# An encoder layer on eight cores: grid attention in query tiles of 8 rows by 16 columns, tokens reordered on chip

## The chip, the cores and the metric

The kernel runs on the 8 cores of one Trainium2 chip. Each core works on 10240 tokens of its own, with no traffic between cores. The metric is the device time of the slowest core in microseconds. A core has five engines with a queue each: TensorE (PE, with its weight loads PEld), VectorE (DVE), ScalarE (ACT), GpSimd (POOL) and SyncE (SP), and 16 DMA engines that all queues share.

## What is computed

One encoder layer on 10 sequences of 8192 tokens, width 1024. Tokens of a sequence stand in a grid of 128 rows by 64 columns. Cut to what matters:

```python
h = rms_norm(x, g_pre) * (1 + scale) + shift          # shift, scale, gate from c (per sequence)
qa, ka, va, za, qb, kb, vb, zb, ga, gb = split(h @ w_in)
# (A) neighbourhood attention, 8 heads of 64: each query sees 8 rows x 16 columns of the grid
#     around it (clipped at the sequence's first and last row and at the grid's sides),
#     with a learned bias by row and column distance
oa = neighbourhood_attention(qa, ka, va, na_rpb) * silu(za)
# (B) sliding window |t-s| <= 128, 8 query heads on 2 key heads, ALiBi, a sink per head
ob = sliding_window_attention(qb, kb, vb, sw_sink) * silu(zb)
merged = sigmoid(ga) * (oa @ w_pa) + sigmoid(gb) * (ob @ w_pb)
y = x + gate * rms_norm(merged @ w_out, g_post)
```

## The kernel before

A core treats its tokens in 20 blocks of 512 (8 grid rows) and, for keys, 256 tokens of halo on either side. `work_order` writes one list of items for the whole run by hand, and each engine walks through that list and takes what is its own. So the order on every engine is fixed, and an engine waits in order for semaphores.

*Items.* `X`, `NS`, `NC`: load 128 tokens, their sum of squares and their scaling (ACT, L571 and L577; POOL computes 1/rms between the two, L856 and L859). `T`: transposes to hT (TensorE L410, then ACT L588, which applies scale and shift). The fills `KA KB VB VA QA QB Z G P Y` are projections: each accumulates 8 (P: 4) matmuls of 512 columns in one of 4 PSUM banks (`NMM`), and may start when the bank's fill of four earlier is emptied. KA, KB, QA, QB, Z, G are read by ACT (L593 to L612), VA, VB, Z, P, Y by DVE. `m12` holds the two products of P, which POOL adds into mT (L886). `turn` transposes the gated attention output of a tile of 128 tokens (L419, eight transposes; DVE copies them to oT, L800). For Y, ACT squares (L622) and DVE multiplies by the gate row GG (L786), POOL computes the norm, DVE adds the residual (L795), and POOL writes y (L902).

*Attention.* For each tile of 128 tokens (2 grid rows) there are 5 grid steps (6 at a sequence's edge) against key tiles of 128 tokens, and 3 sliding-window steps. A step: TensorE makes the scores of 8 heads in S (L439: eight matmuls of 128 columns with 64-row stationary tiles; L444: two of 512), ACT takes exp into PT (L629), DVE multiplies by a table (L663; with a flag L660), which has the bias and the mask, and TensorE adds values into OB (L466: eight of 65 columns). S is single, PT has three buffers, and values lag two steps behind scores (`LAG`). After a tile's last step DVE divides (L675 to L690), POOL multiplies by silu(z) (L882). Between steps, projections are put as fills: Z of block k, H (G and P) of k-1, T, KA, VA and so on of k+2, QA and QB of k+1, Y of k-1. QA, QB and oT have two buffers, KA and VA a ring of 12 tiles.

*Weights.* POOL's queue converts all weights to bf16 in DRAM at the start (L813): KA, KVB, VA, QA, QB first, the others (`late_convs`) after the norm of block 0's last tile. SP streams them in units to three buffers of wbuf (L917). Before the first block the modulation is computed from w_ada (L480, L489), and the tables from `rpbx` and `cst` (ACT L548 and L551, DVE L701 to L715).

*Start.* The list begins with norms, T and key and value projections of the half block -1 and blocks 0 and 1, with QA and QB of block 0 between, then the tables, then block 0.

Of the kernel before, what the change touches and what calls it, by code (L numbers as in the profile page):

```python
# [6 lines left out]
F32 = mybir.dt.float32  # L7
# [7 lines left out]
RING = 12  # L15
# [5 lines left out]
NPT = 3  # L21
NMM = 4
LAG = 2
NXR = 3
HEAD_ORDER = [0, 2, 4, 6, 1, 3, 5, 7]

T_M3, T_DM2, T_M1, T_0, T_P1, T_DP2, T_P3, T_IM2, T_IP2 = range(9)
NTN = 9
SM_SSQ, SM_RSTD, SM_MH, SM_ES, SM_F, SM_OMF, SM_Y, SM_RD = 0, 4, 8, 9, 17, 25, 33, 41


def na_steps(i):


    bi, b = i % 16, i // 16
    f, omf = SM_F + b, SM_OMF + b
    if bi == 0:
        return [(-2, ("flag", T_IM2, omf)), (-1, ("flag", T_M1, omf)), (0, ("TN", T_0)), (1, ("TN", T_P1)),
                (2, ("full", T_IP2, T_DP2, f)), (3, ("flag", T_P3, f))]
    if bi == 1:  # L40
        return [(-2, ("flag", T_IM2, omf)), (-1, ("TN", T_M1)), (0, ("TN", T_0)), (1, ("TN", T_P1)),
                (2, ("full", T_IP2, T_DP2, f))]
    if bi == 15:
        return [(-3, ("flag", T_M3, f + 1)), (-2, ("full", T_IM2, T_DM2, f + 1)), (-1, ("TN", T_M1)), (0, ("TN", T_0)),
                (1, ("flag", T_P1, omf + 1)), (2, ("flag", T_IP2, omf + 1))]
    if bi == 14:
        return [(-2, ("full", T_IM2, T_DM2, f + 1)), (-1, ("TN", T_M1)), (0, ("TN", T_0)), (1, ("TN", T_P1)),
                (2, ("flag", T_IP2, omf + 1))]
    return [(-2, ("TN", T_IM2)), (-1, ("TN", T_M1)), (0, ("TN", T_0)), (1, ("TN", T_P1)), (2, ("TN", T_IP2))]


def sw_steps(i):
    bi, b = i % 16, i // 16
    out = [(o, ("TS", o + 1)) for o in (-1, 0, 1)]
    if bi == 0:
        out[0] = (-1, ("sflag", 0, SM_OMF + b))
    if bi == 15:
        out[2] = (1, ("sflag", 2, SM_OMF + b + 1))
    return out


def steps(i, kind):
    return na_steps(i) if kind == 0 else sw_steps(i)


def kv_items(k, n_tb):

    nt = 4 if 0 <= k < n_tb else 2
    return ([("T", k, j) for j in range(4)], [("KA", k, mc) for mc in range(4)] + [("KB", k), ("VB", k)]
            + [("VA", k, t) for t in range(nt)])  # L70


def q_items(k):
    return [("QA", k, mc) for mc in range(4)] + [("QB", k, mc) for mc in range(4)]

# [12 lines left out]
def weight(item):  # L88
    return {"P": 0.5, "T": 0.35, "turn": 0.35}.get(item[0], 1.0)


def work_order(n_tb):


    order = []
    for k in (-1, 0, 1):
        nt = 2 if k == -1 else 4
        order += [("X", k, t) for t in range(min(nt, 2))]
        for t in range(nt):
            order += [("NS", k, t), ("NC", k, t)]  # L100
            if t + 2 < nt:
                order.append(("X", k, t + 2))
        tr, kv = kv_items(k, n_tb)
        order += tr + kv
        if k == 0:
            order += q_items(0)
    order.append(("tables",))
    nt2 = {k: (0 if k + 2 > n_tb else 2 if k + 2 == n_tb else 4) for k in range(n_tb)}
    order += [("X", 2, 0), ("X", 2, 1)]
    lagging = []  # L110
    later = []

    def value_step():
        k, t, kind, jo = lagging.pop(0)
        order.append(("pv", k, t, kind, jo))
        if jo == len(steps(4 * k + t, kind)) - 1:
            order.append(("fin", k, t, kind))
            if kind == 1:
                later.append([3, ("turn", k, t)])

    for k in range(n_tb):
# [8 lines left out]
        for j in range(4):  # L130
            fills += tr[j:j + 1] + ys[2 * j:2 * j + 2]
# [10 lines left out]
        for si, s in enumerate(st):  # L142
# [10 lines left out]
            for w in later:  # L153
                w[0] -= 1
# [904 lines left out]
```

## Time and profile before

| | |
|---|---|
| median of 3 runs | 2868.82 us (2863.87 to 2872.68) |
| profiled execution, span of the slowest core | 2866.3 us (cores 2841.0 to 2866.3) |
| PE busy | 2641.0 us, 92% |
| DVE, ACT, POOL busy | 1402.9 us (49%), 1464.8 us (51%), 703.8 us (25%) |
| median span of each die | 2855.7 and 2852.3 us |

The page gives busy times of the engines over the whole span, and a strip of 40 slices with busy tenths. TensorE's strip reads 3753799999999999999999999999999999999987: slices are 72 us, so the first five, 360 us, are a stretch of another kind. A group of instructions stands on a line with its operation, tiles, count, busy time and mean time; behind the bar comes the engine's idle time ahead of it, and who ended it.

### The profile page before, as it was taken

What the parts mean: (1) busy time and instruction counts of PE and PEld (TensorE: products, weight loads), DVE (VectorE), ACT (ScalarE), POOL (GpSimd) and SP (SyncE); (2) the same over time, 40 slices, a digit from 0 to 9 for tenths busy, and PEclk for the clock granted to TensorE, in tenths of its full rate; (3) what the DMA queues carried; (4) which work ended last, traced back from release to release, by engine and by line L of the source; (5) the groups of instructions that cost most, each with busy time, mean ns of one, the idle gap of its engine ahead of it and who ended that gap; (6) DMA issues with size and microseconds to landing.
All of it is one profiled execution on the core that took longest, in us unless ns stands there. A gap on an engine that the chain in (4) does not pass through costs nothing.

```text
span 2866.3 us, 60454 instructions; the slowest of 8 cores (2841.0 to 2866.3 us)
## 1 busy us (share of the span) xinstructions
PE 2641.0 (92%) x20464; PEld 1314.9 (46%) x20464; DVE 1402.9 (49%) x2417; ACT 1464.8 (51%) x2182; POOL 703.8 (25%) x1023
## 2 busy tenths in 40 slices
PE   3753799999999999999999999999999999999987
PEld 3521344444444444444444444444444444454533
DVE  0000655555555545555554455654554555555662
ACT  0123655555555555555555554555555555555532
POOL 1031122222232222222232222222222222222232
PEclk9976999999999999999999999999999999999989
DMA  9899346455556555554555555555555545554544
GB/s 159 233 165 143 119 137 201 149 175 157 166 165 189 186 150 187 160 168 151 191 176 167 177 159 170 157 180 157 179 176 157 183 148 192 161 164 141 171 147 132
DMA packets 303270, 476.05 MB, mean 166 GB/s; under 512 B 44136, under 2 KB 247016, under 8 KB 281984
## 3 DMA queue, kind: packets, MB, share of 16 engines
q1 hardware_dynamic: 226112, 329.04, 36.9%
q0 software_dynamic: 64768, 99.10, 14.5%
q10 hardware_dynamic: 12096, 44.05, 4.9%
q8 instruction: 178, 2.92, 0.4%
q14 instruction: 116, 0.95, 0.1%
HBM read 445.37 MB, written 57.18 MB: 175 GB/s over the span
## 4 chain that ended last, share of the span: by engine, by line
PE 78%; DMA 9%; issue 5%; POOL 3%; DVE 2%; ACT 2%; SPq 1%; DVEq 0%; POOLq 0%; ACTq 0%
PE MM L398 33%; PE MM L390 19%; PE MM L524 10%; DMA y<-xr 6%; PE OB L466 5%; PE S L439 4%; PE S L444 2%; DMA hT<-w_ada 2%; PE OB L480 1%; PE MM L419 1%; PE MM L510 1%; DMA xs<-xe 1%; POOL win_bf L813 1%; DVE xr L795 1%; PE MM L410 1%
## 5 line engine op out<-in xcount | busy, mean ns | idle before, releaser
L398 PE MATMUL MM<-hT,wbuf 128*128 128x512 bf16 (+1 forms) x4720 | 1118.3, 381 | 11.6 <-ACT hT L588 10.4
L629 ACT ACTIVATE PT<-S 128x1024 bf16<-128x1024 f32 x650 | 664.9, 1023 | 286.1 <-PE S L439 143.9
L398 PEld LDWEIGHTS MM<-hT,wbuf 128*128 128x128 bf16 x4720 | 425.6, 99 | 482.1 <-issue 46.5
L612 ACT ACTIVATE th<-MM 128x512 f32<-128x512 f32 x480 | 286.7, 597 | 474.0 <-PE MM L398 351.4
L663 DVE TENSOR_TENSOR PT<-PT,TN 128x1024 bf16<-128x1024 bf16 x350 | 277.1, 792 | 392.6 <-ACT PT L629 390.0
L390 PE MATMUL MM<-wbuf,hT 128*128 128x512 bf16 x1952 | 462.8, 381 | 0.6 <-DVE VA L759 0.6
L886 POOL TENSOR_TENSOR mT<-m 128x512 bf16<-128x512 f32 x160 | 214.6, 1341 | 569.4 <-DVE m L776 568.3
L882 POOL TENSOR_TENSOR oab<-otmp,sz 128x256 bf16<-128x256 f32 x320 | 218.2, 703 | 429.5 <-DVE otmp L690 428.6
L663 DVE TENSOR_TENSOR PT<-PT,TS 128x1024 bf16<-128x1024 bf16 x230 | 189.3, 823 | 258.8 <-ACT PT L629 258.6
L524 PE MATMUL MM<-oT,wbuf 128*128 128x512 bf16 x1280 | 315.3, 380 | 0.0
L390 PE MATMUL MM<-wbuf,mT 128*128 128x512 bf16 x1280 | 305.0, 382 | 5.9 <-POOL mT L886 5.9
L390 PEld LDWEIGHTS MM<-wbuf,hT 128*128 128x128 bf16 x1952 | 173.7, 98 | 195.2 <-issue 11.3
L776 DVE SCALAR_TENSOR_TENSOR m<-th,MM 128x512 f32<-128x512 f32 x320 | 213.0, 683 | 99.9 <-PE MM L524 99.8
L466 PEld LDWEIGHTS OB<-VA,PT 128*128 128x128 bf16 x3280 | 152.6, 98 | 128.1 <-issue 43.1
L466 PE MATMUL OB<-VA,PT 128*128 128x65 bf16 x3280 | 168.1, 194 | 32.2 <-DVE otmp L690 21.2
L390 PEld LDWEIGHTS MM<-wbuf,mT 128*128 128x128 bf16 x1280 | 115.9, 98 | 133.4 <-issue 17.1
L588 ACT ACTIVATE hT<-MM,mod 128x512 bf16<-128x512 bf16 (+1 forms) x176 | 123.2, 765 | 95.3 <-PE MM L410 95.3
L767 DVE SCALAR_TENSOR_TENSOR sz<-th,MM 128x512 bf16<-128x512 f32 x160 | 109.9, 687 | 119.1 <-ACT th L612 97.0
L439 PE MATMUL S<-QA,KA 64*128 64x128 bf16 x3280 | 163.7, 219 | 4.0 <-ACT PT L629 3.8
L439 PEld LDWEIGHTS S<-QA,KA 64*128 64x128 bf16 x3280 | 93.0, 94 | 161.5 <-issue 158.2
L856 POOL TENSOR_SCALAR small<-small 128x1 f32<-128x1 f32 x84 | 17.4, 208 | 603.2 <-ACT xn L571 603.2
L524 PEld LDWEIGHTS MM<-oT,wbuf 128*128 128x128 bf16 x1280 | 109.3, 98 | 116.5 <-issue 8.8
(75 smaller groups left out, 2128.3 us busy)
## 6 DMA issues: line engine op xcount, KB each, us to landing
wbuf<-win_bf SPq DMA_DIRECT2D x164, 1024.0 KB, 5.6
wbuf<-win_bf SPq DMA_DIRECT2D x160, 768.0 KB, 5.8
xs<-xe ACTq DMA_DIRECT2D x84, 512.0 KB, 4.7
xr<-xe POOLq DMA_DIRECT2D x80, 512.0 KB, 5.5
y<-xr POOLq DMA_DIRECT2D x80, 512.0 KB, 6.0
hT<-w_ada SPq DMA_DIRECT2D x12, 1024.0 KB, 12.5
wbuf<-win_bf SPq DMA_DIRECT2D x22, 512.0 KB, 8.7
win_bf<-w_in POOLq DMA_DIRECT2D x5, 1024.0 KB, 28.6
```

The costliest lines, as they stand in the source:

```text
L390: m = e.matmul(bank[:, 0:n], lhsT=src[:, kc, t * 128:(t + 1) * 128], rhs=wbuf[:, ws, kc, c0:c0 + n], start=(kc == 0), stop=(kc == 7))
L398: m = e.matmul(bank[:, 0:ntok], lhsT=wbuf[:, ws, kc, c0:c0 + 128], rhs=src[:, kc, 0:ntok], start=(kc == 0), stop=(kc == 7))
L439: m = e.matmul(sc[:, c:c + 128], lhsT=KA[hf * 64:(hf + 1) * 64, ks, hh, :], rhs=QA[hf * 64:(hf + 1) * 64, hb, hh, t * 128:(t + 1) * 128], ...
L466: m = e.matmul(OB[hf][:, hh * 65:(hh + 1) * 65], lhsT=PT[:, n % NPT, c:c + 128], rhs=rhs, start=(jo == 0 and hh == 0), stop=(jo == len(st) ...
L524: m = e.matmul(bank[:, :], lhsT=wbuf[:, ws, pi * 4 + c, 256:384], rhs=oT[:, k % 2, pi * 4 + c, :], start=(c == 0), stop=(c == 3))
L588: e.activation(out=hT[:, k % 3, kc, 0:nt * 128], in_=bank[:, kc2 * 512:kc2 * 512 + nt * 128], func=AF.Identity, scale=mod[:, 0, kc, s:s + ...
L612: e.activation(out=th[:, i % 2, :], in_=bank[:, :], func=AF.Tanh, scale=0.5).then_inc(s_th, 1)
L629: e.activation(out=PT[:, n % NPT, :], in_=S[:, :], func=AF.Exp).then_inc(s_exp, 1)
L663: e.tensor_tensor(out=pt, in0=pt, in1=table, op=ALU.mult).then_inc(s_p, 1)
L776: e.scalar_tensor_tensor(out=m12[:, pi, :], in0=th[:, i % 2, :], scalar=1.0, in1=bank[:, :], op0=ALU.add, op1=ALU.mult).then_inc(s_m, 1)
L882: e.tensor_tensor(out=dst, in0=tv, in1=zz, op=ALU.mult).then_inc(s_oab, 1)
L886: e.tensor_tensor(out=mT[:, fc, :], in0=m12[:, 0, :], in1=m12[:, 1, :], op=ALU.add).then_inc(s_mT, 1)
```

## The change

Keys and queries of the grid attention get other tiles. Key blocks (index j, 0 to 20) are 512 tokens that begin 4 rows ahead of the query block, so queries of block k see exactly key blocks k and k+1. Inside a key block there are four key tiles of 8 rows by 16 columns; query tiles of 8 rows by 16 columns lie half a tile off them. A grid step is (block, four heads x, key tile and block y): 4 score matmuls of 192 or 256 queries and 8 value matmuls, two output units at a time. There are 16 of them in a block, and 12 sliding-window steps as before.

- ACT writes hT in another order of tokens inside each row (`T`), KA and QA are reordered in their copies (QA in two copies). VA takes its stationary tile from hT with a step of four. POOL gathers the Z tokens of the grid tiles in a new tile `hZ` (`hz` items, 8 copies a block), and Z of the next block waits for them. The grid output is turned back by scattered DVE copies; the mT add on POOL puts tokens in row order again.
- QA, QB and oT have one buffer. QB moves to its own block, QA of k+1 stays the last fill of block k, not before the grid steps of k are over; KA and VA have two blocks.
- `turn` has four transposes, for one kind: five tile pieces of the grid are turned as four, one after the other, and four of the sliding window.
- In blocks that touch a possible sequence edge (k % 4 is 0 or 3) half the grid steps blend their table: four DVE operations instead of one; the others have a flag product.
- At the start the list has norms of blocks 0 and 1, T and projections of both, QA of block 0, then `hz` of block 0. `late_convs` comes after the norm of block 1's last tile and has QB's eight conversions in it. The tables need 4 loads instead of 7; `cst` grows from 1280 to 2496 columns and lies in xr.

The core of the diff:

```diff
+GROUPS = ((0, 3), (1, 5), (3, 7), (5, 8))
+def na_steps(k):
+    return [(k, 0, hh, y) for hh in range(2) for y in range(8)]
+def sw_steps(k):
+    return [(k, 1, t, y) for t in range(4) for y in range(3)]
...
+        if more:
+            late = four("KA", k + 2) + four("VA", k + 2) + four("QA", k + 1)
+            for i in range(6):
+                fills += late[2 * i:2 * i + 2] + [("hz", k + 1, i)]
...
+            return not (f[0] in ("KA", "QA") and si < n_na - 1 or f[0] == "VA" and si < n_na + LAG)
...
-    QA = sb("QA", [128, 2, 4, 512], BF16)
+    QA = sb("QA", [128, 4, 512], BF16)
...
+        def query_features(item, ws, c0):
...
+            if k % 3 < 2:
+                for kc in range(8):
+                    m = e.matmul(bank[:, :], lhsT=wbuf[:, ws, kc, c0:c0 + 128], rhs=hT[:, kc, o:o + 512],
+                                 start=(kc == 0), stop=(kc == 7))
+            else:
+                for a in (0, 256):
+                    for kc in range(8):
+                        m = e.matmul(bank[:, a:a + 256], lhsT=wbuf[:, ws, kc, c0:c0 + 128],
+                                     rhs=block_tokens(k, kc, a, a + 256), start=(kc == 0), stop=(kc == 7))
...
+            if kind == 0 and x == 0 and y == 0:
+                e.wait_ge(s_QA, 8 * (k + 1))
+                e.wait_ge(s_KA, 4 * (k + 2))
...
+                b, g = y // 2, y % 2
+                lo, hi = GROUPS[b]
+                for hp in range(2):
+                    for hf in range(2):
+                        c = hf * 512 + hp * 256
+                        m = e.matmul(S[:, c:c + 64 * (hi - lo)],
+                                     lhsT=KA[hf * 64:(hf + 1) * 64, (k + g) % 2, 2 * x + hp, b * 128:(b + 1) * 128],
+                                     rhs=QA[hf * 64:(hf + 1) * 64, 2 * x + hp, 64 * lo:64 * hi],
+                                     start=(hp == 0), stop=(hp == 1), skip_group_check=True)
...
+                if item[2] == 0:
+                    if t == 0:
+                        e.wait_ge(s_hZ, 8 * (k + 1))
+                    rows(item, lambda kc: query_tile(kc, t), unit_of_work(item))
...
+                for s in range(2):
+                    e.mul(out=to[:, s], in_=of[:, s], mul=0.125).then_inc(s_QA, 1)
...
+                    for i, h in enumerate((2 * t - 1, 2 * t) if t else (0, 7)):
+                        e.tensor_copy(out=to[:, :, h % 2, :, :, h // 2], in_=of[:, :, i, :, :]).then_inc(s_oT, 1)
...
-                if k == 0 and t == 3:
+                if k == 1 and t == 3:
                     late_convs()
...
+                if part == 0:
+                    e.tensor_copy(out=dst[:, :, 1, 1:4], in_=src[:, :, 0, 1:4]).then_inc(s_hZ, 1)
+                elif part == 1:
+                    e.tensor_copy(out=dst[:, :, 0, 1:4], in_=src[:, :, 1, 0:3]).then_inc(s_hZ, 1)
+                else:
+                    e.tensor_copy(out=dst[:, :, 0, 0], in_=src[:, :, 0, 0]).then_inc(s_hZ, 1)
+                    e.tensor_copy(out=dst[:, :, 1, 0], in_=src[:, :, 1, 3]).then_inc(s_hZ, 1)
...
+                m = [m12[:, i, :].rearrange("p (r c b) -> p r b c", c=16, b=4) for i in range(2)]
+                e.tensor_tensor(out=mT[:, fc, :].rearrange("p (r b c) -> p r b c", b=4, c=16), in0=m[0], in1=m[1],
+                                op=ALU.add).then_inc(s_mT, 1)
```

By the new list the stretch of fills, steps and turns around a block's end is, for block 9: `G 8:7, P 8:7, step, T 11:0, Y 8:0:0, values, turn 1, turn 2, turn 3, turn 0, Y 8:0:1, ...` and later `Y 8:3:1, KA 11 (4), VA 11 (4), QA 10 (4)` with seven steps and six hz items among them, then the first scores of block 10, Z 10:0:0.

## Rows read from the trace of the kernel before

**Rows 1.** The page's first line: span of the slowest core.
```profile
span 2866.3 us, 60454 instructions; the slowest of 8 cores (2841.0 to 2866.3 us)
```

**Rows 2.** Windows: stretch, busy us of each engine (instructions), granted PE clock, DMA share, GB/s.
```profile
1000.00:1500.00 500.00, 493.86 (x3912) 240.83 (x3912) 269.84 (x465) 279.52 (x414) 127.83 (x186) 1.00 0.53 169
```

**Rows 3.** Timeline of SP: first and last load of GG (start, duration).
```profile
367.25 0.38 SPq L950 DMA_DIRECT2D GG<-ggd  x1
...
2427.75 0.38 SPq L950 DMA_DIRECT2D GG<-ggd  x1
```

**Rows 4.** Timeline of TensorE in block 19: start, duration, what, count.
```profile
2736.38 0.61 PE L419 MATMUL MM<-idb,oab 128*128 128x128 bf16 x8
2736.92 0.40 PE L439 MATMUL S<-QA,KA 64*128 64x128 bf16 x8
2737.25 1.90 PE L398 MATMUL MM<-hT,wbuf 128*128 128x512 bf16 x8
2738.99 0.41 PE L466 MATMUL OB<-VA,PT 128*128 128x65 bf16 x8
2739.24 1.02 PE L524 MATMUL MM<-oT,wbuf 128*128 128x512 bf16 x4
2740.19 0.39 PE L444 MATMUL S<-QB,KB 64*128 64x512 bf16 x2
...
2750.49 0.41 PE L466 MATMUL OB<-VB,PT 128*128 128x65 bf16 x8
2750.83 0.40 PE L439 MATMUL S<-QA,KA 64*128 64x128 bf16 x8
```

**Rows 5.** Groups by line: shapes, count | busy us, mean ns | idle before, releasers.
```profile
L629 ACT ACTIVATE PT<-S 128x1024 bf16<-128x1024 f32 x650 | 664.9, 1023 | 286.1 <-PE S L439 143.9 <-PE S L444 140.7 <-issue 0.3
L466 PE MATMUL OB<-VA,PT 128*128 128x65 bf16 x3280 | 168.1, 194 | 32.2 <-DVE otmp L690 21.2 <-DVE PT L660 10.9
L660 DVE SCALAR_TENSOR_TENSOR PT<-PT,small,TN 128x1024 bf16<-128x1024 bf16 x40 | 52.2, 1306 | 57.1 <-ACT PT L629 56.8 <-DVE TS L715 0.3
```

**Rows 6.** Groups by line, each shape apart: copies, squares, products, adds.
```profile
L886 POOL TENSOR_TENSOR mT<-m 128x512 bf16<-128x512 f32 x160 | 214.6, 1341 | 569.4 <-DVE m L776 568.3
L786 DVE TENSOR_TENSOR t<-MM,GG 128x512 f32<-128x512 f32 x160 | 109.8, 690 | 87.1 <-ACT oT L622 81.2 <-DVE xr L795 0.5
L622 ACT ACTIVATE oT<-MM 128x512 bf16<-128x512 f32 x160 | 96.1, 601 | 109.6 <-PE MM L390 106.8 <-POOL small L896 2.6
L800 DVE COPY oT<-MM 128x1024 bf16<-128x1024 bf16 x80 | 55.0, 687 | 31.1 <-PE MM L419 31.1
L600 ACT CAST KA<-MM 128x256 bf16<-128x256 f32 x8 | 3.0, 372 | 6.5 <-PE MM L398 6.3 <-issue 0.2
```

**Rows 7.** Waits: us in total, times, longest us.
```profile
POOL xr L835 <- DMA y<-xr: 211.7, 49, 7.1
...
PE OB L466 <- DVE otmp L690: 33.5, 28, 4.3
```

**Rows 8.** Timelines of TensorE, then POOL, 100 to 330 us (idle time before in brackets).
```profile
183.82 13.97 PE L398 MATMUL MM<-hT,wbuf 128*128 128x512 bf16 x64 [1.19 <-DMA wbuf<-win_bf]
256.34 3.55 PE L410 MATMUL MM<-idb,xn 128*128 128x128 bf16 x32 [58.55 <-ACT xn L577]
...
300.30 0.60 PE L466 MATMUL OB<-VA,PT 128*128 128x65 bf16 x8 [10.85 <-DVE PT L660]
...
154.32 3.47 POOL L813 DMA_DIRECT2D win_bf<-w_in  x4
...
232.05 1.72 POOL L813 DMA_DIRECT2D win_bf<-w_out  x2 [5.16 <-issue]
```

**Rows 9.** Timeline of TensorE, 0 to 105 us; DMA queue shares, 150 to 340 us.
```profile
60.09 41.10 PE L480 MATMUL OB<-TNB,hT 128*128 128x8 f32 x192 [7.61 <-DMA hT<-w_ada]
...
q0 software_dynamic: 29536, 11.54, 62.2%
```

More of the change, by code:

```diff
@@ L85, in out_items, with norm_items, four @@
     return [("Y", k, t, half) for t in range(4) for half in range(2)]
-def weight(item):
-    return {"P": 0.5, "T": 0.35, "turn": 0.35}.get(item[0], 1.0)
+def norm_items(j):
+    out = [("X", j, 0), ("X", j, 1)]
+    for t in range(4):
+        out += [("NS", j, t), ("NC", j, t)]
+        if t + 2 < 4:
+            out.append(("X", j, t + 2))
+    return out
+def four(what, k):
+    return [(what, k, i) for i in range(4)]
 def work_order(n_tb):
     order = []
[L96 to L106, printed above, removed]
+    order += norm_items(0) + four("T", 0) + norm_items(1) + four("KA", 0) + four("VA", 0) + [("KB", 0), ("VB", 0)]
+    order += four("T", 1) + four("KA", 1) + four("VA", 1) + [("KB", 1), ("VB", 1)] + four("QA", 0)
+    order += [("hz", 0, i) for i in range(6)]
@@ L107, in work_order @@
     order.append(("tables",))
-    nt2 = {k: (0 if k + 2 > n_tb else 2 if k + 2 == n_tb else 4) for k in range(n_tb)}
     order += [("X", 2, 0), ("X", 2, 1)]
     lagging = []
-    later = []
-    def value_step():
[L114 to L119, printed above, removed]
-    for k in range(n_tb):
-        st = [(k, t, kind, jo) for t in range(4) for kind in range(2) for jo in range(len(steps(4 * k + t, kind)))]
-        fills = [("Z", k, zi, t) for zi in range(2) for t in range(4)]
+    turns = []
@@ L147, in work_order @@
             half = (done + goal) / 2
-            while fills and done + weight(fills[0]) / 2 < half:
+            while fills and done + weight(fills[0]) / 2 < half and ready(fills[0], si):
                 done += weight(fills[0])
@@ L152, in work_order @@
                 value_step()
-            for w in later:
+            for w in turns:
                 w[0] -= 1
-            while later and later[0][0] <= 0:
-                order.append(later.pop(0)[1])
-            while fills and done + weight(fills[0]) / 2 < goal:
+            turns_go()
+            while fills and done + weight(fills[0]) / 2 < goal and ready(fills[0], si):
                 done += weight(fills[0])
@@ L162, in work_order @@
         value_step()
-    order += [w[1] for w in later]
+    order += [w[1] for w in turns]
     order += h_items(n_tb - 1) + out_items(n_tb - 1)
@@ L807, in dve_prog @@
                 tables()
-                made[0] = 0
     def pool_prog(e):
```

872 lines of the change are left out of this document (527 added, 345 removed).

## Prediction, made before the changed kernel ran

> **What bounds the kernel now.** I read the window view first: in the middle of the run TensorE is busy 493.9 of 500 us, so it is the bound there and nothing else is near it (DVE 269.8, ScalarE 279.5, POOL 127.8) [rows 2]. The modulated-gate row of `GG` is fetched once in four blocks of 512 tokens; first and last fetch are 2060.5 us and 16 blocks apart, so a block takes 128.8 us [rows 3]. Then the timeline of TensorE, for the pace of its pieces, taken from start to start, since matmuls overlap at their ends [rows 4]: a fill of eight 512-column matmuls 1.74 us (2737.25 to 2738.99), one step's scores 0.33 us, its values 0.25 us ahead of a fill and 0.34 us ahead of scores, eight transposes 0.54 us. Last the start-up, since the steady part is only some nine tenths of the span. There TensorE stands still from the end of the Q projections (183.82 + 13.97) to 256.34, for xn of the third block [rows 8]. xn waits for its 1/rms, which POOL computes, and POOL is busy handing out the late weight conversions from 154.32 to 233.8 [rows 8]. The first values follow at 300.30 [rows 8]. All terms are made against the profiled execution, 2866.3 us [rows 1]; the median of the three timed runs is 2868.8, so 2.5 us are added at the end.
>
> **1. Fewer grid steps (TensorE).** Now there are 3280 value matmuls of the grid attention, 8 a step, so 410 steps [rows 5], 20.5 a block. After the change a block has 2 groups of 4 heads x 8 (4 key tiles x 2 key blocks) = 16 steps, 320 in all. 90 steps fall away at 0.33 + 0.25 to 0.34; with 0.27 for the values, as most have a fill behind them, 0.60 us each: **-54 us** (52 to 60). Of the 320 left, values stay 8 matmuls of 65 columns. Scores become 4 matmuls of 192 or 256 columns, two at a time on the two halves of the array: 2 x 224 = 448 columns in a row against 4 x 128 = 512. The sliding step's scores, two 512-column matmuls side by side, show the same 0.39 us as the eight of 128 columns (0.40) [rows 4], so it is the columns that count. 64 columns fewer at the pace of a fill (1.74 / 4096 = 0.425 ns a column) are 27 ns: **-8.5 us** (0 to -15). ScalarE loses 90 exponentials of 1023 ns and DVE as many products [rows 5]; neither sets the end, so this counts as nothing.
>
> **2. What TensorE gets on top.** Query blocks now straddle two key blocks, and the ring of hT has three: for k % 3 = 2 (6 of 20 blocks) they wrap around its end, and the 24 fills of QA, QB and G take 16 matmuls of 256 columns in place of 8 of 512. The columns are the same; 1152 extra starts at 3 to 10 ns (no row has such a stream at full clock; the lower end is what a 512-column matmul shows over its columns at 2.4 GHz, 217.5 - 213.3 ns): **+5 us** (3 to 12). `turn` becomes 8 groups of 4 transposes instead of 4 of 8; half of 0.54 plus a start-up share of 0.04 each: **+6 us** (0 to 12). VA reads its stationary tile from hT at a step of four elements. Its 672 weight loads lie beside 217 ns of streaming; now a load takes about 0.1 us of that, so it would have to double before it costs anything: nothing (if it does not fit, 100 ns x 672 = 67 us; I take that only as a tail).
>
> **3. A wait at each block boundary.** QA and QB lose their second buffer. QB goes to the head of its own block and stays hidden; QA of block k+1 may be written only when the grid steps of k are over, and is the last fill of block k. The next instruction on TensorE is the first score of k+1, which waits for the last of the two ScalarE copies that reorder that fill. A 256-column copy takes 372 ns [rows 6]; two and their signals 0.9 us. Behind that score in TensorE's queue stand the Z fills and the value step of the old block, so nothing fills the hole: 19 x 0.95 = **+18 us** (0.9 to 1.8 us each, the upper end if the strided PSUM read halves ScalarE's pace: 17 to 34).
>
> **4. Four turns in a row.** The grid's tiles 1, 2, 3 and the edge tile are turned together, between Y(0,0) and Y(0,1), and there are 4 PSUM banks. In order of fills: T, Y00, turn, turn, turn, turn, Y01. The fourth turn needs the bank of Y00, which is square (601 ns) and then product (690 ns) away [rows 6], 1.7 us with 0.4 for signals; TensorE has a value step and three turns meanwhile, 0.3 + 3 x 0.27 = 1.1 us. A hole of 0.6. Y01 then needs the bank of the first turn, whose evacuation is two scattered DVE copies of 256 elements, some 0.35 us each (a quarter of the 687 ns copy of 1024 is 0.17, and the cast of 1024 in one go hides the fixed part; 0.17 to 0.45). They end at 1.7 + 0.7 + 0.1 = 2.5 us, TensorE is there at 1.7 + 0.27: 0.5 us more. That is 1.1 us, and somewhat more where DVE is in a 0.7 us product: **+22 us** for 20 blocks (0 to 40).
>
> **5. POOL.** New are the `hz` copies, 4096 elements a block per partition. No row has a copy on POOL; the nearest is its add, 1341 ns for 512 elements, 2.6 ns an element [rows 6]; with one operand instead of two it may be half. So 5.3 to 10.7 us a block; I take 10.7. The mT add now reads with a step of 16 bytes. The engine is idle for three quarters of the time [rows 2], so what matters is where they stand: Z of the next block waits for all eight copies. Between the last output tile and that Z, TensorE has 11 fills and 7 steps, 11 x 1.74 + 7 x 0.6 = 23.3 us. POOL has the copies (10.7), six gate products (128x256, half the add's size, so 0.7 us each, 4.2), and what it is late: it waits for the previous y to land before it loads xr, up to 7.1 us [rows 7]. That is 22.0 us: covered, barely: **0**. After QA the same reckoning with the last gate pair ahead of the last three copies (2.0 + 1.34 us) ends about 1 us before Z needs it. For the strided mT read the rows say nothing of steps: a DVE product that follows needs m12 free one fill pair later, 3.5 us, so both 1.34 and twice that are covered, and only the last add ahead of the last Y fills is bare, +0.7 us at most.
> The Trainium skill (GPSIMD Engine Reference, Performance pitfalls for Q7 kernels) says that POOL's reads at a step of more than 8 bytes cost about half as much again. By it the adds would take 2.0 us and POOL 5.4 us more a block, away from the boundary; the sum would move by 0.7 us. No run here shows it yet.
>
> **6. DVE in edge blocks.** 10 of 20 blocks touch a possible sequence edge. Half of their grid steps take a product with a flag (now 1306 ns [rows 5]), half four smaller operations in place of one, some 2 us. That is 16 us more a block at 16 steps x about 1.65 against 0.7, for 10 blocks; the old kernel had 60 such steps. DVE goes from 54% to some 65% in these. A step is 4.2 us long, so the product stays ahead of its value step; I give half a microsecond a block for values that wait for an output bank: **+5 us** (0 to 20). Those waits are 33.5 us in all now [rows 7].
>
> **7. Start-up.** The conversions move behind the norms of both first blocks, so the hole for xn (58.55 us before 256.34 [rows 8]) goes. But the first Z now needs the first `hz`, and that stands behind the conversions in POOL's queue, and the eight QB conversions (8192 of the small packets) join them. Price of those: 29536 packets of that queue took 62.2% of 190 us, 4.0 ns a packet over the 16 engines, so +33 us for 8192 [rows 9]. Start of the conversions: the same 8192 packets leave the first 90 us, where TensorE waited for w_ada until 60.09 [rows 9] although its own 192 later matmuls run through in 41 us; I take 12 us of gain there (0 to 20). Norms of the second block follow at once, so the conversions begin near 154 - 12 - 4 = 138, POOL is free 80 + 33 us later at 251, hz ends near 262. Without the gain, 277. The old kernel had three scores and three Z fills done when its values began at 300.30, so its start counts as 294. The new one has less behind it: half a key block and QB, 36864 columns and 16 transposes, 16 us. 262 + 16 - 294 = -16, without the gain -1. **-12 us** (-40, if the queue drains faster once the early loads are gone, to +20).
>
> **Sum.** 2866.3 - 54 - 8.5 + 5 + 6 + 18 + 22 + 0 + 5 - 12 = 2847.8, plus 2.5 and rounded: **2850 us**. Its own range with the small ends is 2815 to 2880.
>
> **Rivals.** (a) *The holes are covered.* The turns find their banks free, QA is drained in the shade, and the start gains 40 us: 2850 - 22 - 9 - 28 - 5 = 2786. For it: DVE and ScalarE idle almost half the time [rows 2]. Against: both holes follow from the order of the queue, not from load.
> (b) *POOL becomes late at the boundary; slower.* The margin in step 5 is about 1 us. If y lands later than 7.1 us twice in a row, or the copies cost more than 2.6 ns an element because of their runs of eight, Z waits. From 23.3 us of POOL work in that stretch each further microsecond costs 19. At 26.3 us it is 3 x 19 = 57: 2907. For it: 211.7 us of POOL's waiting is for y to land [rows 7], and gates, hz, norms, res stand in one queue. Against: the add is a two-operand instruction and most likely overprices the copy.
> (c) *The change doesn't do what it says*: the time of a grid step is no longer 0.6 but 0.7 to 0.75 us, because units alternate between two output banks inside a step and each first matmul waits for the division just before. 320 x 0.12 = 38: 2888, slower by 0.7%. For it: the waits for an output bank that there are now reach 4.3 us [rows 7]; against: a division is now one reciprocal and one product, and a whole step passes before the bank is needed.
>
> **Chances.** Forecast 0.5, (a) 0.25, (b) 0.15, (c) 0.1. A measurement here tells 0.3% from no change (8.6 us). The forecast's own share splits 0.35 faster, 0.09 within, 0.06 slower; (a) is faster; of (b) and (c) 0.03 is within and 0.22 slower: faster 0.60, same 0.12, slower 0.28. The range takes in (a) nearly whole and (b) to its working: 2782 to 2905.
>
> **What would show it.** 560 exponentials instead of 650 and 2560 + 1280 grid matmuls. The block period in the distance of GG fetches: 128.8 now; by this account 3.1 us less for the steps, and 0.25 + 0.3 + 0.9 + 1.1 + 0.25 more for parts 2, 3, 4 and 6, so 128.5; 126 to 127 would be (a), 131.5 (b). TensorE's waits for the QA copies about 0.9 us, 19 times; for the bank of a turn about 1 us, 20 times; for hZ none beyond the first. In the start-up the hole ends with POOL's hz near 262. The prediction is wrong if Z waits for hZ in every block, if the first Z stands beyond 290, or if weight loads of VA show beside idle TensorE.

## The result, and the profile after the change

The changed kernel takes 3081.66 us in the median of four runs (3019.22 to 3293.61), against 2868.9 us of the kernel before on the same chip (four runs, 2863.87 to 2872.68). In two of the four runs all cores of one die had a lower granted clock (0.82 to 0.90) than the others, which lengthened them; they, and such runs of the experiments, are left out below. The two others, 3019.22 and 3023.52 us, give a ratio of **1.0535** (95% interval 1.0513 to 1.0558): 5.4% slower. I had forecast 2850 with a range up to 2905.

From the page of the changed kernel: the span, the busy times, two strips of 40 slices (75 us each), and four groups of its fifth part (count | busy us, mean ns | idle before, releaser).

```profile
span 3021.9 us, 58678 instructions; the slowest of 8 cores (2986.2 to 3021.9 us)
PE 2657.6 (88%) x18856; PEld 1380.0 (46%) x18856; DVE 1531.5 (51%) x2803; ACT 1343.3 (44%) x2188; POOL 939.0 (31%) x1183
...
PE   3757989898999999898989999998989898999977
...
PEclk9978999999999999999999999999989999999989
...
L789 ACT ACTIVATE PT<-S 128x1024 bf16<-128x1024 f32 (+1 forms) x560 | 538.6, 962 | 427.9 <-PE S L569 296.2
...
L1131 POOL TENSOR_TENSOR mT<-m 128x512 bf16<-128x512 f32 x160 | 339.5, 2122 | 406.6 <-DVE m L993 406.4
L499 PE MATMUL MM<-wbuf,mT 128*128 128x512 bf16 x1280 | 337.2, 412 | 74.9 <-POOL mT L1131 61.6
...
L1107 POOL TENSOR_TENSOR oabS<-otmp,sz 128x256 bf16<-128x256 f32 x160 | 106.0, 682 | 246.5 <-DVE otmp L870 245.6
```

The change did what it says: 560 exponentials of 0.96 us stand where 650 were [rows 5], and TensorE has 18856 instructions instead of 20464. Yet its busy time has grown from 2641.0 to 2657.6 us: fewer instructions, and some of them slower, as the timeline below shows. And it is no longer busy throughout; 8s have come into its strip. The mT add has gone from 1341 ns [rows 6] to 2122.

The window that answers to [rows 2] (PE, PEld, DVE, ACT, POOL busy, granted clock, DMA share, GB/s), one more of the same view behind it:

```profile
1000.00:1500.00 500.00, 463.76 (x3448) 245.40 (x3447) 270.41 (x494) 239.37 (x387) 156.45 (x194) 0.96 0.49 154
...
2000.00:2500.00 500.00, 457.69 (x3260) 231.11 (x3259) 270.63 (x488) 233.90 (x378) 159.66 (x192) 0.95 0.49 153
```

The timeline of SP, first and last fetch of GG:

```profile
336.72 0.32 SPq L1195 DMA_DIRECT2D GG<-ggd  x1
...
2556.08 0.38 SPq L1195 DMA_DIRECT2D GG<-ggd  x1
```

TensorE idles 36 to 42 us in 500 where it idled 6, at a granted clock of 0.95 to 0.96 of 2.4 GHz where it had 1.00. The fetches are 2219.4 us apart, so a block takes 138.7 us instead of 128.8. That splits the 155.6 us between the two profiled executions: the start is 30.5 us shorter (336.72 against 367.25 [rows 3]), the 16 blocks between the fetches are 158.9 us longer, and what follows the last fetch is 27.3 us longer (465.8 against 438.6). Start and end are parted only roughly by this: the first fetch comes while block 0's last fills run in the kernel before, and 9 us behind block 1's first score (327.60) in the changed one.

What TensorE waited for, by the view of waits (us in total, times, longest us), and POOL's longest wait for a transfer:

```profile
PE MM L542 <- POOL oabS L1107: 110.4, 29, 9.7
PE MM L499 <- POOL mT L1131: 61.6, 20, 3.7
...
PE MM L499 <- POOL hZ L1124: 39.9, 1, 39.9
PE S L562 <- ACT QA L748: 22.2, 20, 1.1
PE MM L542 <- DVE t L1003: 15.1, 19, 1.3
PE MM L499 <- DVE oT L1021: 13.3, 18, 0.8
...
POOL xr L1060 <- DMA y<-xr: 228.0, 52, 9.6
```

The two largest are waits that I had not priced: the turns of the sliding window wait for POOL's gate products, and in every block the first Y fill waits for the last mT add. One block of TensorE's timeline shows both (start, duration; in brackets the idle time before):

```profile
1094.24 0.62 PE L532 MATMUL MM<-idb,xn 128*128 128x128 bf16 x8
1097.75 3.45 PE L499 MATMUL MM<-wbuf,mT 128*128 128x512 bf16 x8 [2.89 <-POOL mT L1131]
...
1103.10 0.38 PE L542 MATMUL MM<-idb,oabN 128*128 128x128 bf16 x4 [0.98 <-DVE t L1003]
1104.25 3.49 PE L499 MATMUL MM<-wbuf,mT 128*128 128x512 bf16 x8 [0.76 <-DVE oT L1021]
...
1108.48 1.89 PE L499 MATMUL MM<-wbuf,mT 128*128 128x512 bf16 x8
...
1139.22 0.58 PE L542 MATMUL MM<-idb,oabS 128*128 128x128 bf16 x4 [6.21 <-POOL oabS L1107]
1139.59 3.04 PE L499 MATMUL MM<-wbuf,hT 128*128 128x512 bf16 x8
...
1156.37 0.34 PE L562 MATMUL S<-QA,KA 64*128 64x192 bf16 x4 [1.11 <-ACT QA L748]
1156.71 1.89 PE L499 MATMUL MM<-wbuf,hZ 128*128 128x512 bf16 x8
```

and POOL's timeline beside it:

```profile
1117.51 0.60 POOL L1060 DMA_DIRECT2D xr<-xe  x1 [3.08 <-DMA y<-xr]
...
1118.66 1.30 POOL L1107 TENSOR_TENSOR oabS<-otmp,sz 128x256 bf16<-128x256 f32 x2
...
1124.88 0.62 POOL L1060 DMA_DIRECT2D xr<-xe  x1 [3.48 <-DMA y<-xr]
...
1135.68 0.61 POOL L1060 DMA_DIRECT2D xr<-xe  x1 [8.58 <-DMA y<-xr]
...
1136.83 0.89 POOL L1119 COPY hZ<-hT 128x768 bf16<-128x768 bf16 x1
1137.68 1.29 POOL L1107 TENSOR_TENSOR oabS<-otmp,sz 128x256 bf16<-128x256 f32 x2
```

POOL does nothing in the 8.6 us before 1135.68: it stands in its queue at the load of the next `xr`, until a written `y` has landed. The gate products stand behind, and the turn on TensorE waits until they end at 1138.97. Behind the waits of 2.89 and 6.21 us a fill takes 3.0 to 3.5 us for eight matmuls, and so does the one behind the two bank waits (0.98 and 0.76) that follow the first; undisturbed ones show 1.89, and so does the one behind the 1.11 us wait for QA. The windows of the first and the last of these fills (columns as above) have TensorE busy throughout, the first at a granted clock of 0.51, which is the lower level, 1.2 GHz, the last at 1.00:

```profile
1097.75:1101.00 3.25, 3.25 (x8) 1.13 (x9) 0.19 (x1) 0.00 (x0) 0.00 (x0) 0.51 0.13 55
...
1156.40:1160.50 4.10, 4.10 (x29) 1.82 (x30) 1.31 (x3) 1.41 (x2) 0.00 (x0) 1.00 0.59 240
```

The accounts of a block close. Idle time in the windows from 500 to 2500 us is 160.6 us in 2000, so 11.1 us of a 138.7 us block; before it was 28.7, so 1.9 of 128.8. The waits named give 5.0 (oabS, without the last block's 10 us), 3.1 (mT), 1.4 (banks of the turns) and 1.1 (QA), in all 10.6. Idle time thus explains +9.2 of the +9.9. The steps that fell away and the small extras of steps 1 and 2 should give -2.6, so some 3 us a block are left for fills at the slower pace behind the holes. The timeline has them: in the 15 blocks from 540 to 2530 us the fill behind every mT wait (2.9 to 3.7 us), behind every long oabS wait (3.4 to 9.7 us) and behind five of the bank waits takes 2.9 to 3.6 us, 3.5 us a block above 1.89. The fills behind the QA waits take 1.89 in every block. The mT fills average 416 ns a matmul in 1000 to 2000 us where before they averaged 379.

### The profile page after: what moved, and what is told of

Its sections match the earlier page's. It is cut to its first block, busy times and chain, and to the rows that moved or that the text cites. A ratio compares the mean times of both kernels' runs of the same rounds, so it can differ in the third digit from the quotient of the medians.

```text
span 3021.9 us, 58678 instructions; the slowest of 8 cores (2986.2 to 3021.9 us)
## 1 busy us (share of the span) xinstructions
PE 2657.6 (88%) x18856; PEld 1380.0 (46%) x18856; DVE 1531.5 (51%) x2803; ACT 1343.3 (44%) x2188; POOL 939.0 (31%) x1183
## 4 chain that ended last, share of the span: by engine, by line
PE 67%; DMA 14%; issue 7%; POOL 5%; DVE 3%; ACT 2%; SPq 0%; DVEq 0%; POOLq 0%; ACTq 0%
PE MM L516 19%; PE MM L499 17%; DMA y<-xr 12%; PE MM L521 9%; PE MM L675 8%; PE S L562 3%; PE OB L597 3%; DMA hT<-w_ada 2%; POOL mT L1131 1%; PE MM L506 1%; PE OB L621 1%; PE S L569 1%; POOL win_bf L1034 1%; PE MM L652 1%; POOL oabS L1107 1%
## 5 line engine op out<-in xcount | busy, mean ns | idle before, releaser
L789 ACT ACTIVATE PT<-S 128x1024 bf16<-128x1024 f32 (+1 forms) x560 | 538.6, 962 | 427.9 <-PE S L569 296.2
L516 PE MATMUL MM<-hT,wbuf 128*128 128x512 bf16 x2688 | 640.0, 382 | 1.9 <-DMA wbuf<-win_bf 1.9
L1131 POOL TENSOR_TENSOR mT<-m 128x512 bf16<-128x512 f32 x160 | 339.5, 2122 | 406.6 <-DVE m L993 406.4
L499 PE MATMUL MM<-wbuf,mT 128*128 128x512 bf16 x1280 | 337.2, 412 | 74.9 <-POOL mT L1131 61.6
L499 PE MATMUL MM<-wbuf,hT 128*128 128x512 bf16 x1312 | 342.7, 409 | 11.2 <-ACT KA L754 11.2
L521 PE MATMUL MM<-hT,wbuf 128*128 128x256 bf16 x2304 | 275.6, 273 | 0.0
L850 DVE TENSOR_TENSOR PT<-PT,TN 128x768 bf16<-128x768 bf16 (+1 forms) x160 | 133.1, 832 | 201.5 <-ACT PT L789 201.5
L506 PE MATMUL MM<-hT,wbuf 128*128 128x512 bf16 x840 | 201.7, 389 | 11.4 <-ACT hT L739 11.4
L777 ACT ACTIVATE ysq<-MM 128x512 bf16<-128x512 f32 x160 | 96.5, 603 | 245.6 <-PE MM L499 239.7
L499 PE MATMUL MM<-wbuf,hZ 128*128 128x512 bf16 x640 | 153.7, 383 | 40.1 <-POOL hZ L1124 39.9
L1107 POOL TENSOR_TENSOR oabS<-otmp,sz 128x256 bf16<-128x256 f32 x160 | 106.0, 682 | 246.5 <-DVE otmp L870 245.6
L1003 DVE TENSOR_TENSOR t<-MM,GG 128x512 f32<-128x512 f32 x160 | 110.2, 690 | 132.3 <-ACT ysq L777 126.8
```

The lines of the kernel that those rows point to most:

```text
L499: m = e.matmul(bank[:, :], lhsT=lhs(kc), rhs=wbuf[:, ws, kc, :], start=(kc == 0), stop=(kc == 7))
L506: m = e.matmul(bank[:, :], lhsT=wbuf[:, ws, kc, c0:c0 + 128], rhs=hT[:, kc, o:o + 512], start=(kc == 0), stop=(kc == 7))
L516: m = e.matmul(bank[:, :], lhsT=wbuf[:, ws, kc, c0:c0 + 128], rhs=hT[:, kc, o:o + 512], start=(kc == 0), stop=(kc == 7))
L521: m = e.matmul(bank[:, a:a + 256], lhsT=wbuf[:, ws, kc, c0:c0 + 128], rhs=block_tokens(k, kc, a, a + 256), start=(kc == 0), stop=(kc == 7))
L789: e.activation(out=pt, in_=sc, func=AF.Exp).then_inc(s_exp, 1)
L850: e.tensor_tensor(out=pt, in0=pt, in1=table, op=ALU.mult).then_inc(s_p, 1)
```

## The experiments

My theory after this reading: POOL waits for y to land, the sliding turns are only two steps behind their tile's last values, and so that wait reaches TensorE; the last P and the first Y have nothing between them any more. The rival: POOL simply has too much work (hZ copies and dearer adds).

The experiments ran on three chips. The kernel before took 2871.7 us there beside e1 to e4 (median of nine), 2876.6 beside e5 to e8 (a single run) and 2867.1 beside e9 to e12 (median of five), so a difference between these groups, or to the changed kernel, is sure to some 8 us only. e5, e11 and e12 rest on one run each.

**e1: four buffers for `xr` in place of three.** POOL's work stays; only the wait for y goes.

```diff
-NXR = 3
+NXR = 4
```

> The changed kernel with four xr buffers instead of three, nothing else. Its POOL waits 228.0 us for y to land before it loads xr again (52 times, longest 9.6), and the gate products of the sliding window queue behind that, so TensorE waits 110.4 us for them (29 times) and reruns its next microseconds at a lower granted clock. If y's landing is the cause: POOL's wait for y falls below 40 us, TensorE's wait on the sliding gates below 30 us, the time by 100 to 150 us to 2875 to 2925. Rival, POOL has too much work of its own (hz copies 117 us, mT adds 339.5 us): the waits for y fall as well, but TensorE still waits for the gates, 80 us or more, and the time falls by less than 40 us.

2905.79 and 2892.87 us, ratio to the kernel before 1.0096 (1.0042 to 1.015), so some 122 us gained. POOL no longer waits for y at the load of xr (0.6 us of other waits are left there, where 228.0 us were for y). Waits of TensorE:

```profile
PE MM L499 <- POOL mT L1131: 62.1, 20, 3.7
...
PE MM L542 <- POOL oabS L1107: 12.7, 10, 5.8
```

The wait for the gates falls from 110.4 to 12.7 us with POOL's work unchanged. POOL's load is not the cause; waiting for the transfer is.

**e2: the sliding turn four steps behind instead of two.** The wait for y stays; TensorE asks later.

```diff
-            turns.append([2, ("turn", k, 1, x)])
+            turns.append([4, ("turn", k, 1, x)])
```

> The changed kernel with the turn of a sliding-window tile put four steps behind its last value step instead of two, nothing else. If it is the distance between gate and turn that was too short for a POOL that is late by up to 9.6 us: two steps more are some 8 us, TensorE's wait for the sliding gates falls from 110.4 to below 40 us although POOL's wait for y stays at 200 us or more, and the time falls by 70 to 120 us. If POOL is late for good, the same wait turns up at the next thing that needs POOL (the first Z, the last turns), and the time falls by less than 30 us.

2884.78 to 2890.32 us, ratio 1.0058 (1.0028 to 1.0087): 133 us gained by one digit. POOL waits as long as ever, and TensorE hardly at all (11.2 of the 11.5 us are the last block's):

```profile
POOL xr L1060 <- DMA y<-xr: 241.6, 53, 8.9
...
PE MM L542 <- POOL oabS L1107: 11.5, 2, 11.2
```

So the wait for y costs nothing by itself; it costs because the turn stands so near. 99 us of waiting gone gave 133 us: the granted clock in the middle rises from 0.96 to 0.98.

**e3: the mT add in the order it has in the kernel before**, without the reordering of tokens (which the output then lacks).

```diff
-                m = [m12[:, i, :].rearrange("p (r c b) -> p r b c", c=16, b=4) for i in range(2)]
-                e.tensor_tensor(out=mT[:, fc, :].rearrange("p (r b c) -> p r b c", b=4, c=16), in0=m[0], in1=m[1],
-                                op=ALU.add).then_inc(s_mT, 1)
+                e.tensor_tensor(out=mT[:, fc, :], in0=m12[:, 0, :], in1=m12[:, 1, :], op=ALU.add).then_inc(s_mT, 1)
```

> The changed kernel with the sum into mT written in the order in which it is read, so the tokens are not put back in row order (this part of the computation is left out, and the output rows are permuted). The add should fall from 2122 to about 1340 ns. If the step of the read is what costs TensorE its 61.6 us wait for mT (20 times): the wait falls by 20 x 0.8 = 16 us to about 45 us and the time by 20 to 40 us, with the clock that comes back. If the wait came from POOL being late with other things ahead of the add, it does not move. The rest of the wait would then be the place: the first Y now stands directly behind the last P, with one transposition fill between.

2988.97 and 2990.09 us, ratio 1.0408 (1.0378 to 1.0438), some 32 us gained. The add, and TensorE's wait for it:

```profile
L1130 POOL TENSOR_TENSOR mT<-m 128x512 bf16<-128x512 f32 x160 | 203.3, 1270 | 484.5 <-DVE m L993 484.3 <-issue 0.2
```
```profile
PE MM L499 <- POOL mT L1130: 42.0, 20, 2.6
```

The step in the read costs 0.85 us an add (2122 against 1270), one of which a block is bare. But 42 of the 62 us of waiting stay without it. The stride is the smaller part; the position is the larger.

**e11: the kernel before, with the four QA fills moved from behind P to ahead of it**, so that Y stands behind P as it does after the change.

```diff
         fills = [("Z", k, zi, t) for zi in range(2) for t in range(4)]
+        qs = q_items(k + 1) if k < n_tb - 1 else []
+        fills += qs[0:4]
...
-        fills += qs[0:4]
```

> The kernel before with its four QA fills moved from between the last P and the first Y to ahead of G and P: the order around Y that the change has, with everything else old. If four fills of 1.74 us there are what hid the way P, product, add, Y: TensorE's wait for mT goes from 5.9 us (2 times) to some 30 to 45 us (20 times 1.5 to 2.2, since the old add takes 1.34 us instead of 2.12), and with the cold stretch behind each hole the time rises by 40 to 90 us to 2910 to 2960. If the change's wait comes from its strided add alone, the old kernel does not mind: within 10 us of 2870.

2918.93 us, 52 us slower than the kernel before on that chip (2867.1; its five runs lie 46 to 55 us below), with nothing else of the change in it.

```profile
PE MM L390 <- POOL mT L886: 42.3, 20, 3.3
```

The kernel before waited there twice, 5.9 us in all. So 36 us of new waiting cost about 52 us. The same position costs the old kernel and the new one the same 42 us of waiting when the add is in order.

**e5: e2, and the sliding half of Z moved between P and Y**, to give the add its cover back.

```diff
-        fills += four("QB", k) + z_items(k, 1)
+        fills += four("QB", k)
         if k > 0:
             fills += h_items(k - 1)
+        fills += z_items(k, 1)
+        if k > 0:
             ys = out_items(k - 1)
```

> As the version with the turn four steps behind, and the four Z fills of the sliding window moved from ahead of the G and P fills to between the last P and the first T and Y (four fills, 7 us). Theory: TensorE's wait of 61.6 us for mT (20 times, 3.1 us each) is there because the first Y stands directly behind the last P, 0.7 us of product and 2.1 us of add away; seven us of other fills cover it. Then the wait for mT goes to under 5 us, and each hole's cold stretch behind it goes too (two fills at twice the time): 60 + some 30 us, so 2790 to 2820 against 2888. Rival, POOL reaches the add late for other reasons: the wait moves to under half only, and the time by less than 30 us.

2765.54 us: 119 to 125 under e2, where 2790 to 2820 was expected: the gain was under-forecast. The wait for the adds is gone (3.5 us, once), and the waits for the turns' banks with it, since the four turns now stand two and two with fills between them. A block takes 125.05 us by the fetches of GG against 131.1 in e2; the removed waits are 3.1 and 1.3 us of these 6.1, and the rest, 1.7 us, fits the fills that no longer run at the slower pace (window 1000 to 1500: 494.06 us busy at 1.00 against 477.40 at 0.98).

**e6: e2, and two buffers for QA again**, its fills at the head of the late ones.

```diff
-            late = four("KA", k + 2) + four("VA", k + 2) + four("QA", k + 1)
+            late = four("QA", k + 1) + four("KA", k + 2) + four("VA", k + 2)
...
-    QA = sb("QA", [128, 4, 512], BF16)
+    QA = sb("QA", [128, 2, 4, 512], BF16)
...
+                if what == "QA" and item[2] == 0:
+                    e.wait_ge(s_hT, C.hT["T", k + 1, 3])
```

> As the version with the turn four steps behind, with QA given back its second buffer and put ahead of KA and VA in the last fills of a block. Step 3 of the prediction priced the single QA buffer at 18 us; the trace has 22.2 us of waits for it (20 times). They should go to 0, and nothing else, so 2860 to 2872 against 2888; a hole of 1.1 us alone should not cost clock. Rival: the wait passes on to VA's copies ahead of the first values or to KA, and the time stays within 0.3% of 2888.

2861.16 and 2862.76 us, 26 us under e2. The wait for QA is gone (1.0 us, once, is left). The single QA buffer cost 22.2 us of waiting, which step 3 had priced at 18. The other 4 us are not the slower pace, since the fills behind these waits take 1.89 us; they lie within what two chips differ by.

**e7: e2, and the mT add with its reads in order and its writes at a step of 32 bytes.**

```diff
-                m = [m12[:, i, :].rearrange("p (r c b) -> p r b c", c=16, b=4) for i in range(2)]
-                e.tensor_tensor(out=mT[:, fc, :].rearrange("p (r b c) -> p r b c", b=4, c=16), in0=m[0], in1=m[1],
+                m = [m12[:, i, :].rearrange("p (r c b) -> p r c b", c=16, b=4) for i in range(2)]
+                e.tensor_tensor(out=mT[:, fc, :].rearrange("p (r b c) -> p r c b", b=4, c=16), in0=m[0], in1=m[1],
```

> As the version with the turn four steps behind, but the add into mT reads m12 in order and writes mT with the step (16 elements, 32 bytes), so it does the same reordering. If POOL's cost is in reads at a step of 16 bytes, the add returns from 2122 to about 1340 ns, TensorE's wait for mT falls from 61.6 to some 42 us (as in the run without the reordering, 42.0), and the time by 20 to 30 us to 2858 to 2868. If a step costs the same on either side, the add stays above 2000 ns and nothing moves.

A miss: 2886.23 and 2895.83 us, no better than e2, and the add is dearer than with stepped reads:

```profile
L1131 POOL TENSOR_TENSOR mT<-m 128x512 bf16<-128x512 f32 x160 | 387.1, 2419 | 382.9 <-DVE m L993 382.7 <-issue 0.2
```

**e8: e5, e6 and e7 together, and at most one turn behind a step.**

```diff
-            while turns and turns[0][0] <= 0 and not any(f[0] == "P" and f[1] < turns[0][1][1] for f in fills):
+            if turns and turns[0][0] <= 0 and not any(f[0] == "P" and f[1] < turns[0][1][1] for f in fills):
```

> All repairs of the order together: turn four steps behind, Z between the last P and T, two QA buffers ahead of KA, the add that writes with the step, and at most one turn after each step instead of four grid turns in a row. Step 4 of the prediction priced the four turns at 22 us; the trace has 28.4 us of such waits. If the account of holes is right, the only idle time left on TensorE in the steady part is that of the kernel before, and the gain of the fewer steps (62 us) is seen: 2770 to 2800, and a block period of 125 to 126.5 us. If the period stays above 128.8, the steps themselves are worth less than I took them for.

2732.45 and 2747.2 us, where 2770 to 2800 was expected, and a block in 123.1 us, where 125 to 126.5 was. That is 26 us under e5, as much as the second QA buffer gave in e6, so no gain is left that would be the single turns' own: e5 already had no wait for their banks. With the cover restored, TensorE waits for an add of 2.4 us once in the whole run (3.7 us).

**e9: e8 with the add as in the change** (stepped reads).

> All repairs of the order as before (turn four steps behind, Z between last P and T, two QA buffers ahead of KA, one turn a step), but with the add into mT reading at the step as the changed kernel does, since writing at the step proved dearer (2400 to 2419 ns against 2122). The add has four Z fills of cover, so 0.3 us more or less an add should not reach TensorE: 2730 to 2745, the same as with the write step (2732 and 2747). If POOL was still on the path somewhere: 10 us or more faster than that.

2732.5 us median of 4 (2729.66 to 2738.08), ratio to the kernel before **0.9535** (0.9514 to 0.9556), faster than both kernels. The 289 us under the changed kernel are, within 8 us, the sum of the steps: 133 for the turn (e2), 122 for the cover of the add and the banks (e5), 26 for QA (e6). A window of it, and all that TensorE still waits for above 10 us:

```profile
1500.00:2000.00 500.00, 500.00 (x3774) 262.71 (x3772) 321.69 (x558) 267.05 (x435) 180.28 (x227) 1.00 0.55 178
```
```profile
PE OB L623 <- DMA hT<-w_ada: 48.4, 3, 39.1
PE MM L501 <- POOL hZ L1128: 45.2, 2, 44.9
PE MM L501 <- ACT KA L758: 12.9, 1, 12.9
PE MM L544 <- POOL oabS L1111: 10.7, 1, 10.7
```

All four stand in the start or the last block.

**e12: e9 with the sliding turn two steps behind again**, so the one digit undone in the best version.

> The version with all repairs except that the sliding turn is again two steps behind its tile's last values. If two steps are too few for a POOL that waits for y to land, the wait for the sliding gates is back at 60 to 110 us with its cold stretches, 2800 to 2870. If the other repairs have made POOL punctual enough, within 15 us of the version with four steps (2730 to 2745).

2861.43 us, 129 us over e9, on the same chip. It is nearly the price between e2 and the changed kernel (133).

```profile
PE MM L544 <- POOL oabS L1111: 102.2, 32, 6.4
```

**e4: the kernel before, with the late conversions behind the norms of block 1**, for the start alone.

```diff
-                if k == 0 and t == 3:
+                if k == 1 and t == 3:
```

> The kernel before with the one line moved that the change moved in its start: the late weight conversions come after the norm of block 1's last tile instead of block 0's. The 58.5 us hole for xn of block 1 should go, and the first values start earlier than 300.3 us. If the start-up gain of the changed kernel (first GG load 336.7 instead of 367.3 us) comes from this move: 20 to 35 us faster, 2835 to 2850. If it comes from having less work ahead of the first block: under 8 us, as the conversions then end later and the first blocks wait for their weights.

2861.34 us median of 6, ratio 0.9965 (0.9952 to 0.9978): 10 us gained where 20 to 35 were expected. TensorE's timeline of it, three rows:

```profile
217.96 3.57 PE L410 MATMUL MM<-idb,xn 128*128 128x128 bf16 x32 [21.29 <-ACT xn L577]
...
261.95 0.60 PE L466 MATMUL OB<-VA,PT 128*128 128x65 bf16 x8 [10.86 <-DVE PT L660]
...
293.72 0.61 PE L439 MATMUL S<-QA,KA 64*128 64x128 bf16 x8 [26.63 <-ACT PT L629]
```

The hole for xn shrinks from 58.5 [rows 8] to 21.3 us and the first values come at 261.95 instead of 300.30, but then a score waits 26.6 us until 293.72. POOL issues its last two conversions from 288.74 on. The conversions start 62 us later (216.41 against 154.32) and end 57 us later, and what stands behind them on POOL's queue waits in place of what did before. So this move by itself is about a third of the changed kernel's gain at the start.

**e10: e9, with the late conversions of H and OUT handed out one for each `fin` of block 0** (`late_convs` stops behind ZB; a generator is advanced in `fin`).

> The version with all repairs, and the late conversions cut in two: ZA, QB and ZB after the norms as now, those of the gates and of the output projection one unit at a time behind each division of block 0. The 40 us wait for the first hZ (one time, behind the conversions in POOL's queue) should shrink to 5 to 15 us, so 20 to 30 us faster: 2700 to 2720. Rival, the DMA engines are full with conversions in that stretch anyway (share above 1.0): block 0 then starts early and waits for weights or for gates behind the conversions, and the time falls by less than 8 us.

2732.26 us median of 4, ratio 0.9534 (0.9505 to 0.9563): no gain over e9. The 45 us hole for hZ is gone and the first GG fetch comes at 302.93 instead of 326.59; but TensorE waits 12.1 us for a weight unit and 10.0 for the first product, and the next four blocks take 505.5 us against e9's 494.0, the last four between fetches 496.7 against 490.9, and what follows the last fetch 441.3 against 434.9. That is the whole of the 24 us; why the later two are longer stays open.

## Why the prediction was wrong, point by point

The sign was wrong. Most terms held; step 5 failed, in both its halves, and rival (b) had only the first piece of the chain.

- **Step 1** (-54, -8.5): the count is right (560 exponentials). Grid scores now go 0.27 us (192 columns) and 0.32 (256) from start to start where 0.33 stood. In e9, where nothing covers it, a block takes 122.9 us against 128.8 before. Of these 5.9 us, 1.6 are idle time of the kernel before that is gone and some 0.6 its clock of 0.99 to 1.00; about 1 us more than the terms say stays unplaced (the clock's share is an estimate from the rounded windows).
- **Step 2**: 16 matmuls of 256 columns take 1.75 us, what 8 of 512 take; the step of four in VA's weight loads left no idle TensorE. Right, and the 5 us were still too much.
- **Step 3**: 22.2 us in 20 waits against 18. Right; taking the waits away gave 26 us in e6.
- **Step 4**: 15.1 + 13.3 = 28.4 us against 22. Right in mechanism and nearly in size.
- **Step 5, the failed one.** "Covered, barely: 0" looked at one reader of POOL's queue, the Z of the next block. That one held: after the first hZ no Z waited, though not for the reason given. POOL's lateness was more than the 7.1 us allowed once: in the block shown above the chain of waits has three landings of y in a row, 4.8, 6.2 and 9.6 us, each y being issued behind the load that waited for the last one. The cheaper copies made up for part of it. The hZ copies cost 116.8 us in all, 5.8 a block, the lower end of my 5.3 to 10.7. But the same queue feeds the sliding turns, and these I never placed: their lead fell from three steps to two (`later.append([3, ...])` became `turns.append([2, ...])`), in the very stretch where POOL loads xr after each Y. I cited the 211.7 us of waiting for y [rows 7] and priced it against Z alone. It cost 129 to 133 us (e2, e12).
  The second half, "only the last add is bare, +0.7 us at most", took for granted that the stride was what changed. In the kernel before, four QA fills (7 us) stood between P and Y; step 3 moved QA away and I costed the move only where QA went, not at the place that it left. That place lost its cover, 61.6 us of waiting; e11 shows it alone in the old kernel at about 52 us, e3 the stride's share at 32.
  The Trainium skill (GPSIMD Engine Reference, Performance pitfalls for Q7 kernels) has reads at a step above 8 bytes at about half as much again; here it was 58% in the mean (2122 against 1341 ns) and 67% against e3's add (1270). So the price was known well enough; its cover wasn't.
- **The price of a hole.** I priced every hole at its own length. That held for the QA waits of 1.1 us. Behind most of the longer ones one fill runs at the lower clock and takes 1 to 1.7 us more, so 99 us of waiting gave 133 (e2) and 36 cost about 52 (e11).
- **Step 6** (+5): edge steps take four operations, and DVE rose from 49% to 51% of the span. TensorE's waits for an output bank are some 7 us in all, less than the 33.5 before [rows 7]. Rival (c) falls with it.
- **Step 7** (-12): the start gained 30.5 us. Sign right, size off, mostly by one term: the eight QB conversions, priced at 33 us by their packets. POOL was busy with conversions from 145.68 (138 predicted) to 233.7 (251), 88 us against 79.5 before, so they cost 9. The first hz copies took 5 us where 11 were allowed. The hole ends at 239.03 where I had 262, and by the prediction's own reckoning that is 239 + 16 - 294 = -39:

```profile
232.20 1.72 POOL L1034 DMA_DIRECT2D win_bf<-w_out  x2 [4.97 <-issue]
233.73 1.07 POOL L1119 COPY hZ<-hT 128x768 bf16<-128x768 bf16 x1
...
238.10 0.57 POOL L1124 COPY hZ<-hT 128x256 bf16<-128x256 bf16 x1
```

- **Rivals.** (a), the holes covered, 2786, is nearest to e5, which still has the QA waits and takes 2765.54; without them e8 and e9 are 39 to 54 us under it. (b) gave 2907 for Z waiting for POOL; it had y's landing, but the reader was the turn and the price, 129 to 133 us against 57, more than twice as high.
- **The signs.** None of the three signs that were to show the prediction wrong came up: Z didn't wait in every block, the first Z stood at 239.03, and no load of VA held TensorE up. They watched the readers that I had thought of. The block period, 138.7 us against 128.5, was the sign that told.

## What to carry to other kernels

For an engine that feeds several readers in one queue, list every reader and its lead over its producer, above all those whose lead the change shortens; a wait for a transfer in that queue is free only while the shortest lead is longer than it. When a piece of work is moved, cost the place that it leaves: what stood on either side of it now meets. And before giving a slower layout up, try its order: here three edits of a hand-written list and a second buffer turned 5.4% slower into 4.7% faster.

## What the runs showed of the hardware

- What a hole on TensorE was followed by, as the timelines show it (a fill of 8 matmuls of 512 columns; 1.9 us undisturbed). Behind waits of 1.1 us for QA: 1.89 us in every block from 540 to 2550 us. In e11, behind waits of 1.7 us for mT: 1.89 in all 6; behind those of 2.0 to 2.6 us: 2.8 to 3.5 us in 6 of 10. In the changed kernel, behind those of 2.9 to 9.7 us from 540 to 2530 us: 2.9 to 3.6 us in all 30. One such fill had a granted clock of 0.51 (1.2 GHz), and full pace came back after it; the clock of the 500 us windows goes down to 0.95 to 0.98 of 2.4 GHz.
- POOL's two-operand add of 512 f32 elements a partition into bf16: 1.27 to 1.34 us in order, 2.11 to 2.12 with reads at a step of 16 bytes, 2.40 to 2.42 with writes at a step of 32 bytes. POOL's copy of bf16 with small runs: 0.89 us for 768 elements, 0.41 for 256 in single rows, and 1.4 ns an element over all of them (116.8 us for 81920), where the add has 2.6.
- A y of 512 KB took up to 9.6 us from its issue until POOL went on (1125.51 to 1135.1 in the chain of waits), where the profile's page gives 5.9 as the median landing.
